# Row buffers in another order, later one-hots, and peer_v split at 944 gathered and 1104 dense columns

### Which function is being tuned?

```python
# PEER: 8 heads, 16 experts each, so 128 (expert, weight) pairs for each of 256 tokens
act = jnp.einsum('tkd,td->tk', peer_u[ii], hh)     # 128 dots of 2048 elements per token
w = gg * jax.nn.gelu(act)
return jnp.einsum('tk,tkd->td', w, peer_v[ii])     # weighted sum of 128 rows of 2048
```

### Which lines change?

The row buffers of slots 192 to 255 are taken in another order, with the waits of their first use set to match. The one-hots that VectorE makes for the first 48 groups are placed five slots later, and the first weighting of the second tile eight slots later. The split of peer_v moves from 1024 and 1024 columns to 944 gathered and 1104 dense ones; the dense product goes into three banks of 368 columns for each tile, the dense read has three buffers, and the dense columns are added to the residual and stored before the last six gathered adds.

```diff
--- before.py
+++ after.py
@@ -32,8 +32,11 @@
 GROUPS = SLOTS // NG
 AHEAD = 4
 HALF = D // 2
+NB, BW = 3, 368
+GCOLS = D - NB * BW
+DENSE_ADDS = 250
 NVG = 6
-NVD = 4
+NVD = 3
 GT = 4
 NWG = P // GT
 NHOT = 2
@@ -41,8 +44,8 @@
 DIAG_LAG = 6
 QT = 32
 PARTS1 = ((0, 64, 0), (64, 32, 64), (96, 32, 96))
-ROW_SLOT = ([n % NG for n in range(SLOTS + 64)] + [(4, 5, 6, 7, 8, 9, 10)[n % 7] for n in range(32)]
-            + [(6, 7, 8, 9, 10)[n % 5] for n in range(32)])
+ROW_SLOT = ([n % NG for n in range(SLOTS + 64)] + [(8, 9, 4, 5, 6, 7, 10)[n % 7] for n in range(32)]
+            + [(6, 7, 10, 8, 9)[n % 5] for n in range(32)])
 ROW_USE = [ROW_SLOT[:n].count(ROW_SLOT[n]) for n in range(TT * SLOTS)]
 ROW_BEFORE = [max((m for m in range(n) if ROW_SLOT[m] == ROW_SLOT[n]), default=None) for n in range(TT * SLOTS)]
 
@@ -57,9 +60,9 @@
 def hot_time(q):
 
     if q < NWG:
-        return SLOTS + 12 + 15 * (q // 4) // 2
+        return SLOTS + 17 + 15 * (q // 4) // 2
     if q < NWG + 16:
-        return SLOTS + 76 + (q - NWG) * 5 // 4
+        return SLOTS + 81 + (q - NWG) * 5 // 4
     return SLOTS + 108 + (q - NWG - 16) * 9 // 4
 
 
@@ -198,7 +201,7 @@
         rows1 = [late[:, 36864:38912], hh[:, 0, :], hh[:, 1, :]]
         vgath = [late[:, 32768 + HALF * k:32768 + HALF * (k + 1)] for k in range(NVG)]
         turned_u = [[late[:, 0:D], late[:, D:2 * D]], [late[:, 36864:38912]] * 2]
-        vdense = [hh[:, :, :].rearrange("p t d -> p (t d)")[:, HALF * k:HALF * (k + 1)] for k in range(NVD)]
+        vdense = [hh[:, :, :].rearrange("p t d -> p (t d)")[:, (D - GCOLS) * k:(D - GCOLS) * (k + 1)] for k in range(NVD)]
 
 
         wide0 = late[:, 0:32768].rearrange("p (c t i) -> p c t i", c=4, t=P)[:, 0:4:3]
@@ -403,13 +406,13 @@
                     sp.wait_ge(dotted, direct(TT * SLOTS))
                 else:
                     sp.wait_ge(vd_used, i - NVD + 1)
-                sp.dma_start(vdense[i % NVD], peer_v[0, i * NKEY:(i + 1) * NKEY, HALF:D]).then_inc(vd_ready[i % NVD], 16)
-            sp.wait_ge(vgathered, TT * SLOTS)
+                sp.dma_start(vdense[i % NVD], peer_v[0, i * NKEY:(i + 1) * NKEY, GCOLS:D]).then_inc(vd_ready[i % NVD], 16)
             for t in range(TT):
-                sp.dma_start(out[0, t * P:(t + 1) * P, 0:HALF], xa[:, t, 0:HALF]).then_inc(stored, 16)
+                sp.wait_ge(dense_out, NB * (t + 1))
+                sp.dma_start(out[0, t * P:(t + 1) * P, GCOLS:D], xa[:, t, GCOLS:D]).then_inc(stored, 16)
             for t in range(TT):
-                sp.wait_ge(dense_out, 2 * t + 2)
-                sp.dma_start(out[0, t * P:(t + 1) * P, HALF:D], xa[:, t, HALF:D]).then_inc(stored, 16)
+                sp.wait_ge(vgathered, TT * (SLOTS - 1) + t + 1)
+                sp.dma_start(out[0, t * P:(t + 1) * P, 0:GCOLS], xa[:, t, 0:GCOLS]).then_inc(stored, 16)
             sp.wait_ge(stored, 2 * 16 * TT)
 
 
@@ -446,12 +449,13 @@
                 else:
                     if n == SLOTS:
                         pool.wait_ge(regrouped, 1)
-                    if k >= NG and ROW_USE[n] == 0:
+                    if n == SLOTS + 64:
                         pool.wait_ge(diag_made, len(ON_PE))
+                    if k == NG + 2 and ROW_USE[n] == 0:
                         pool.wait_ge(dotted, direct(SLOTS + 64))
                     gather(urows[k], peer_u[0], idx1[:, n - SLOTS:n - SLOTS + 1], u_ready[k])
 
-            v_halves = peer_v[0].rearrange("e (h d) -> (e h) d", h=2)
+            v_left = peer_v[0].rearrange("e (r d) -> (e r) d", d=HALF)
             pool.wait_ge(half_ready, TT)
             for n in range(TT * SLOTS):
                 if n >= NVG:
@@ -460,7 +464,7 @@
                     last = max(m for m in range(TT * SLOTS) if ROW_SLOT[m] == NG + n // 2)
                     pool.wait_ge(dotted, direct(last + 1))
                 c = n % TT * SLOTS + n // TT
-                gather(vgath[n % NVG], v_halves, half_idx[:, c:c + 1], vg_ready[n % NVG])
+                gather(vgath[n % NVG][:, 0:GCOLS], v_left, half_idx[:, c:c + 1], vg_ready[n % NVG])
 
 
         @block.scalar
@@ -1338,7 +1342,9 @@
             store_keysT(1)
             for g in range(GROUPS + 2, 2 * GROUPS):
                 if g == GROUPS + 9:
+                    dots(g, 1)
                     weigh(1, 0)
+                    continue
                 if g == GROUPS + 13:
                     weigh(1, 1)
                 dots(g, 1)
@@ -1349,7 +1355,7 @@
                 dve.wait_ge(vg_ready[n % NVG], 16 * (n // NVG + 1))
                 if n >= TT:
                     dve.wait_ge(vgathered, n - TT + 1)
-                V.scalar_tensor_tensor(xa[:, t, 0:HALF], vgath[n % NVG], (acts1 if t else acts)[:, n // TT:n // TT + 1], xa[:, t, 0:HALF],
+                V.scalar_tensor_tensor(xa[:, t, 0:GCOLS], vgath[n % NVG][:, 0:GCOLS], (acts1 if t else acts)[:, n // TT:n // TT + 1], xa[:, t, 0:GCOLS],
                                        ALU.mult, ALU.add).then_inc(vgathered, 1)
 
             weigh(1, 2)
@@ -1357,12 +1363,13 @@
                 make_hot(q)
             dve.wait_ge(weighted, 4)
             for n in range(TT * SLOTS):
+                if n == DENSE_ADDS:
+                    for t in range(TT):
+                        for b in range(NB):
+                            dve.wait_ge(dense_done, NB * t + b + 1)
+                            o = xa[:, t, GCOLS + b * BW:GCOLS + (b + 1) * BW]
+                            V.tensor_tensor(o, ps[:, NB * t + b, 0:BW], o, ALU.add).then_inc(dense_out, 1)
                 add_gathered(n)
-            for t in range(TT):
-                for b in range(2):
-                    dve.wait_ge(dense_done, 2 * t + b + 1)
-                    o = xa[:, t, HALF + b * CW:HALF + (b + 1) * CW]
-                    V.tensor_tensor(o, ps[:, 2 * t + b, :], o, ALU.add).then_inc(dense_out, 1)
 
 
         @block.tensor
@@ -1686,8 +1693,8 @@
             for i in range(NKEY):
                 pe.wait_ge(vd_ready[i % NVD], 16 * (i // NVD + 1))
                 for t in range(TT):
-                    for b in range(2):
-                        ins = T.matmul(ps[:, 2 * t + b, :], wide0[:, i // 64, :, i % 64] if t == 0 else wide1[:, :, i], vdense[i % NVD][:, b * CW:(b + 1) * CW],
+                    for b in range(NB):
+                        ins = T.matmul(ps[:, NB * t + b, 0:BW], wide0[:, i // 64, :, i % 64] if t == 0 else wide1[:, :, i], vdense[i % NVD][:, b * BW:(b + 1) * BW],
                                        start=i == 0, stop=i == NKEY - 1)
                         if i == NKEY - 1:
                             ins.then_inc(dense_done, 1)
```

### Where does the old version spend its time?

How to read it: one execution, slowest core, us unless ns; L and a number is a source line. 1 busy time by engine, 2 the same in 40 slices (tenths; PEclk the granted TensorE clock), 3 DMA queues, 4 the chain that set the end, 5 groups by cost and what they waited for, 6 DMA issues and landing times.

```text
span 2152.9 us, 20563 instructions
## 1 busy us (share of the span) xinstructions
PE 1730.2 (80%) x7556; PEld 1402.1 (65%) x7556; DVE 1502.3 (70%) x2113; ACT 726.9 (34%) x1278; POOL 731.3 (34%) x528
## 2 busy tenths in 40 slices
PE   6999999999999988898688843343226999999970
PEld 5888877888888876787678733332224666666650
DVE  5556344555565655489999988999897666666678
ACT  5444445555554544201223229883231000000000
POOL 0000000000000000055566686667475446444456
PEclk9999999999999999999899975555558999999995
DMA  7555444655565554298999999989697999999998
GB/s 242 181 195 177 146 137 148 223 181 193 195 234 179 193 192 149 93 410 349 389 421 420 421 421 374 406 348 422 274 390 275 410 409 408 409 409 409 409 373 335
DMA packets 185668, 643.24 MB, mean 299 GB/s; under 512 B 23138, under 2 KB 23778, under 8 KB 151906
## 3 DMA queue, kind: packets, MB, share of 16 engines
q0 software_dynamic: 74944, 408.45, 47.3%
q1 hardware_dynamic: 108418, 233.42, 30.3%
q10 hardware_dynamic: 2208, 0.07, 0.1%
HBM read 639.80 MB, written 2.10 MB: 298 GB/s over the span
## 4 chain that ended last, share of the span: by engine, by line
PE 43%; DVE 21%; DMA 21%; POOL 6%; ACT 5%; issue 3%; DVEq 0%; ACTq 0%; POOLq 0%
PE ps L1390 34%; DMA late<-in_peer_v,rope 17%; DVE late L1271 11%; POOL late L432 6%; PE ps L1604 3%; DMA late<-in_peer_u,mask 3%; DVE resid L1352 2%; PE ps L1643 1%; ACT att L831 1%; DMA gains<-in_ln_mix_g 1%; ACT stage L831 1%; PE ps L1423 1%; ACT normed L787 1%; ACT att L838 1%; DVE att L1321 1%
## 5 line engine op out<-in xcount | busy, mean ns | idle before, releaser
L1390 PE MATMUL ps<-weight_parts,rowsT_parts 128*128 128x512 f32 x3264 | 757.3, 392 | 1.4 <-DVE rowsT_parts L1135 1.4
L1390 PEld LDWEIGHTS ps<-weight_parts,rowsT_parts 128*128 128x128 f32 x3264 | 612.6, 189 | 130.1 <-issue 1.8
L883 DVE TENSOR_TENSOR weight_parts<-weight_ring,weight_parts 128x1024 fp32r<-128x1024 f32 x272 | 331.1, 1224 | 338.2 <-ACT weight_parts L479 337.3
L1690 PE MATMUL ps<-normed,late 128*128 128x512 f32 x1024 | 439.8, 592 | 0.7 <-ACT late L806 0.7
L479 ACT ACTIVATE weight_parts<-weight_ring 128x1024 fp32r<-128x1024 f32 x272 | 286.9, 1061 | 374.2 <-PE ps L1390 371.6
L1690 PEld LDWEIGHTS ps<-normed,late 128*128 128x128 f32 x1024 | 302.3, 295 | 137.7 <-ACT late L806 0.9
L1271 DVE CUSTOM_DVE_ANT_0 late<-late,normed 128x2048 f32<-128x2048 f32 x159 | 359.2, 2288 | 20.8 <-DMA late<-in_peer_u,mask 12.6
L432 POOL DMA_INDIRECT late<-in_peer_v,rope x256 | 271.7, 1061 | 251.5 <-DVE resid L1352 227.1
L432 POOL DMA_INDIRECT late<-in_peer_u,expert_idx x128 | 209.2, 1635 | 247.7 <-DVEq L1211 114.9
L432 POOL DMA_INDIRECT late<-in_peer_u,mask x128 | 242.9, 1897 | 119.2 <-DVE tri L1271 86.3
L1352 DVE SCALAR_TENSOR_TENSOR resid<-late,tri,resid 128x1024 f32<-128x1024 f32 x128 | 164.4, 1285 | 88.8 <-DMA late<-in_peer_v,rope 88.8
(11 more groups left out here) (232 smaller groups left out, 1265.7 us busy)
## 6 DMA issues: line engine op xcount, KB each, us to landing
weight_ring<-in_w_in SPq DMA_DIRECT2D x88, 1024.0 KB, 4.9
normed<-in_peer_v SPq DMA_DIRECT2D x128, 512.0 KB, 6.8
weight_ring<-in_w_out SPq DMA_DIRECT2D x16, 1024.0 KB, 5.0
weight_ring<-in_w_peer_q SPq DMA_DIRECT2D x13, 1024.0 KB, 6.1
weight_ring<-in_w_mkv SPq DMA_DIRECT2D x8, 1024.0 KB, 4.9
weight_ring<-in_w_fox_up SPq DMA_DIRECT2D x8, 1024.0 KB, 5.0
weight_ring<-in_w_ret_up SPq DMA_DIRECT2D x8, 1024.0 KB, 5.1
weight_ring<-in_w_mq SPq DMA_DIRECT2D x4, 1024.0 KB, 5.1
```

The costliest lines, as they stand in the source:

```text
L883: V.tensor_tensor(ws[:, 1, n % NRING], raw[:, n // 2 % NRING, n % 2 * KU:(n % 2 + 1) * KU], ws_hi[:, n % NRING], ALU.subtract).then_inc(lo ...
L1390: ins = T.matmul(ps[:, 2 * par + t, :], hTs[:, rp, k0 + KU * i + kk, t * P:(t + 1) * P], ws[:, wp, n % NRING, kk, :], start=i == 0 and kk ...
L1690: ins = T.matmul(ps[:, 2 * t + b, :], wide0[:, i // 64, :, i % 64] if t == 0 else wide1[:, :, i], vdense[i % NVD][:, b * CW:(b + 1) * CW], ...
```

### How long did it take before?

| | us |
|---|---|
| median of 3 runs | 2152.52 (2146.89 to 2157.95) |
| the profiled execution, its own time | 2154.72 |
| span of its trace | 2152.9 |
| TensorE busy | 1730.2 (80%) |
| VectorE busy | 1502.3 (70%) |
| ScalarE busy | 726.9 (34%) |
| GpSimd busy | 731.3 (34%) |

### What happened to the run time?

New time over old: 0.9967, so close to no change.

| | before | after |
|---|---|---|
| median of the timed runs, us | 2151.2 | 2143.42 |
| ratio, with its 95% interval | | 0.9967 (0.9954 to 0.9979) |
| span of the trace, us | 2152.9 | 2148.1 |
| VectorE busy, us | 1502.3 | 1481.7 |
| TensorE busy, us | 1730.2 | 1789.7 |

What follows compares the result with a forecast made beforehand. It took VectorE, with transfer holes, to bound the dots of slots 192 to 255, and transfers at 409 GB/s, beside an always busy TensorE, the output stage. 2152.5 - 14 - 11 = 2127.5 us; predicted 2127, between 2108 and 2148.

Steps and rivals of the forecast that it cites:

- 14 us off by the reordering: Dots of slots 192 to 255: most of a 16 us transfer hole and of VectorE's waits goes, counted together as 14 us.
- 11 us off by the split: Output stage: 5.2 MB less to transfer, 12.8 us at 409 GB/s, counted as 11 us because some stalls are likely.
- 12.8 us off for 5.2 MB less of transfers: Output stage: 10.5 MB off the gather, 5.2 MB more dense read, so 12.8 us less at 409 GB/s.
- stalls with three buffers: Output stage: with three dense buffers some stalls were called likely, so the split was counted as 11 us, not 12.8.
- the holes in the transfers: Dots of slots 192 to 255: DMA share 0.87 from 1400 to 1450 us, 0.67 from 1500 to 1550; 16 us, mostly recoverable.
- The strongest way to slower: Output stage: unhidden weight loads or three buffers starve TensorE, 4.1 us per 128 experts, end near 2175 us; slower had 0.07.
- weight loads of 295 ns hide under 368 columns: Dense product on TensorE: weight loads of 295 ns just fit under the 307 ns of 368 columns.

### Why the forecast went the right way and was three times too large

The forecast was 2127 us from 2152.5: 14 us off by the reordering and 11 us off by the split. Measured: 7.8 us faster, ratio 0.9967 (0.9954 to 0.9979). The direction was right and the time, 2143.4 us, lay in the range of 2108 to 2148, but that was partly luck: a gain put too low hid part of a cost that was all but left out. By the ratios, the reordering is worth 29 us and the split with four buffers 15 us, and going from four buffers to three costs 36 us, which leaves 8 us.

**The main cause.** The reordering (another order of the row buffers, one-hots and weighting placed later) is worth 29 us (with it alone the kernel took 2126.5 us beside 2156.1 us before, ratio 0.9866, so 23 to 35 us by its interval), and the new split with three dense buffers gives 22 us of it back (0.9866 to 0.9967): with the split and its three buffers alone the kernel took 2167.6 us, ratio 1.0057. It is the number of buffers and not the split that costs: the kernel after with a fourth dense buffer took 2109.9 us, ratio 0.9797, 1.7% below the kernel after.

**How it costs.** A group is 128 experts. A buffer comes back to TensorE after one use and one landing of its next load. Beside the gathers the landing took 7.7 us and a run of one group 4.1 us, so three groups take 11.7 us. From the first dense record to the end of the gathers TensorE did 115 groups in 461 us, 4.0 us each, where it can do one in 3.7. The transfer engines were never idle for it: they moved 405 GB/s all the same. The share that the dense read left went to the gathers, which ended early, soon after 2090 us, and the last 13 groups ran nearly alone for 49 us, with the transfer engines busy 51% of it. Bytes were brought forward on the queue that was not the last, which pays nothing. With four buffers the dense product took 475 us instead of 510, and gathers and dense product ended within 11 us of each other.

**The step that failed.** The forecast took 12.8 us off for 5.2 MB less of transfers, and then counted only 1.8 us for stalls with three buffers ("some stalls are likely, so I count 11 us"). The 12.8 us themselves stand up: four buffers at the new split against the reordering alone are 0.9797 and 0.9866, 0.7% or 15 us (the earlier adds and stores are in this too). One buffer fewer, three for four, costs 1.7%, about 36 us, and was mis-sized by a factor of twenty; some 7 of the 36 us are, by the chains of waits, the six adds of the smaller part below. It could be worked out: the page before showed a landing of 6.8 us for 512 KB, the new load is 1.08 times as large, and with three buffers a load has two groups of 3.7 us, 7.4 us, to land. 6.8 times 1.08 is 7.3 us: no slack to speak of, and the landing measured was 7.7 us. With four it has 11 us, and there the landing took 7.9 us and TensorE did not wait.

**The gain of the reordering was put too low.** The forecast was 14 us. From the first peer_u gather of the second tile to the first dense record took 390.8 us before, 368.2 us with the reordering alone and 368.3 us in the kernel after. VectorE's waits for TensorE fell from 16.0 to 3.3 us, and those for the second tile's rows from 13.3 to 2.9 us. The two falls sum to 23 us, as much as the stretch became shorter. The forecast discounted them as overlapping with the holes in the transfers, but in a stretch in which VectorE is busy 90% of the time (361.6 of 400 us from 1240 to 1640 us) what it waited for less came off whole. The holes are no measure of it: from 1400 to 1450 us the share of the transfers rose from 0.87 to 0.99 and from 1500 to 1550 us from 0.67 to 0.84, 14.5 us together. What the three parts of the reordering gave singly, and the few us that it gained beyond 23, no run shows.

**The strongest way to slower.** The forecast's way to a slower kernel, at 2175 us, named this cause: three buffers that starve TensorE to 4.1 us a group. It measured 4.0 us beside the gathers. But it was given as an unlikely case (0.07 for slower), with a low price in the sum, where the durations made it the likeliest one. It came out 27 us too late: 12 us because the dense product started at 1628 us and not at 1640, and 15 us because the product took 510 us and not 525.

**What held.** The weight loads of 295 ns hide under 368 columns: with four buffers a record came every 308 ns, where 307 had been worked out from the columns. So TensorE itself was not the slow part. The Trainium skill, "TensorE: Matmul & The Clock Gate", section "Step-by-step: what each phase is for", says that the next weights load while this tile's matmul runs; the trace agrees, down to a margin of 12 ns.

**A smaller part.** The new kernel adds the dense columns before the last six gathered adds. That fits a kernel whose gathers end last. Here the dense product ends last, and the six adds, one every 1.11 us, wait behind it: with the dense adds moved to the end the kernel took 2138.6 us, ratio 0.9932 (0.9911 to 0.9954), and ended 3.7 us after the last matmul instead of 10.4.

### What carries over to other kernels?

Here two queues shared the transfer engines, and the share that one left was taken by the other (405 and 406 GB/s in total, with three and four buffers), so full transfers say nothing about balance: look at which of the two ends last and keep that one fed. Before taking a buffer away, multiply: buffers less one, times the use time, must be well above the landing time measured beside the traffic that it will meet, here 7.4 us against 7.3 as worked out ahead and 7.7 as measured. And a gain that the rows show twice, as idle time of a nearly full engine and as a hole in the transfers, went by the engine here.

### What did the runs show of the hardware?

A direct load of 552 KB landed in 7.7 us beside the gathers and in 3.8 us without them. Three buffers of 512 KB were short as well (TensorE's weight loads idled 56.2 us for the dense read, the product took 464 instead of 439 us), yet the kernel did not become slower: 2123.8 us beside 2126.5 us with four. Records of 368 columns came every 308 ns even though each needs a weight load of 295 ns. A gather of 944 of a row's 1024 columns occupied GpSimd for a median of 1407 ns, one of all 1024 for 937 ns; the cause is open.
